# Loading w_in two units per transfer, as rows of 16 KB with the contraction rows permuted to match

### What is the reference?

```
D_MODEL = 2048; SEQ = 256; M_HEADS = 8; A_HEADS = 32; P_HEADS = 8; P_TOPK = 16

def rms_norm(x, w):
    xf = x.astype(jnp.float32)
    y = xf * lax.rsqrt(jnp.mean(xf * xf, axis=-1, keepdims=True) + EPS)
    return (y * w.astype(jnp.float32)).astype(x.dtype)

# per layer
#   xn = RMSNorm(x)
#   xn @ w_in, columns: mLSTM q, k, v, output gate, input and forget gate;
#                       SWA q, k, v; two merge gates
#   branch A: short causal conv + SiLU on q, k; chunkwise mLSTM; per-head norm; gate
#   branch B: sliding-window grouped-query attention with sinks
#   y = sigmoid(g_m) * (h_m @ w_proj_m) + sigmoid(g_a) * (h_a @ w_proj_a)
#   x = x + y @ w_out
#   x = x + PEER(RMSNorm(x))      (product keys 128x128, top 16 of 8 heads)
```

### Which lines change?

For the blocks of w_in (all ahead of `B_PA`) one transfer brings two units, 2 MB, read as 128 rows of 16 KB: partition 64a + r gets rows 2r and 2r + 1 of unit a, so each tile of 128 contraction rows holds every other row of a tile of one unit in partitions 0 to 63, and of one of the next unit in 64 to 127. The tokens are turned in that order (`columns_of`): matmuls with the identity, three for each half of the partitions, in place of three transposes of a whole tile. The norm's weights and the gates' weights are brought into it by matmuls and copies at the start (`place_rows`). The key blocks are put into the stream in pairs. The ring of units grows from 7 to 8; the rings of halves shrink from 5 and 4 to 4 and 3. The units behind w_in are loaded one by one as before. The first tiles wait for two scaled quarters of the tokens, not one.

```diff
--- before.py
+++ after.py
@@ -48,7 +48,7 @@
 UW = D * BLK // P // UPB
 HPB = 2 * UPB
 HW = UW // 2
-RAW, HI, LO, GX = 7, 5, 4, 3
+RAW, HI, LO, GX = 8, 4, 3, 3
 KEY_EVERY = 3
 LO_AHEAD = 2
 B_KAVA, B_KM, B_QM, B_QA, B_O, B_GA, B_GM, B_PA, B_V, B_PA2, B_PM, B_WO, B_PQ, B_END = (
@@ -59,12 +59,18 @@
 
 KEY_FROM = B_QM
 STREAM = []
-KEY_UNITS = [(b, q) for b in (B_KAVA, B_KM, B_KM + 1) for q in range(UPB)]
+KEY_PAIRS = [(b, m) for b in (B_KAVA, B_KM, B_KM + 1) for m in range(UPB // 2)]
 for _b in range(B_QM, B_END):
-    for _q in range(UPB):
-        STREAM.append((_b, _q))
-        if _b >= KEY_FROM and KEY_UNITS and (UPB * (_b - KEY_FROM) + _q) % KEY_EVERY == KEY_EVERY - 1:
-            STREAM.append(KEY_UNITS.pop(0))
+    for _m in range(UPB // 2):
+        STREAM += [(_b, 2 * _m), (_b, 2 * _m + 1)]
+        if KEY_PAIRS and (UPB // 2 * (_b - KEY_FROM) + _m) % KEY_EVERY == KEY_EVERY - 1:
+            _k, _n = KEY_PAIRS.pop(0)
+            STREAM += [(_k, 2 * _n), (_k, 2 * _n + 1)]
+LONG = [b < B_PA for b, _ in STREAM]
+LANDS_ON = [(n - n % 2 if LONG[n] else n) % RAW for n in range(len(STREAM))]
+LANDED = []
+for _n in range(len(STREAM)):
+    LANDED.append(16 * sum(LANDS_ON[i] == LANDS_ON[_n] and not (LONG[i] and i % 2) for i in range(_n + 1)))
 END = {b: 2 * n + 2 for n, (b, _) in enumerate(STREAM)}
 ENDING = {u: b for b, u in END.items()}
 
@@ -202,6 +208,7 @@
         win_bias = const[:, C_WIN:C_WIN + WIN]
         valid, invalid = head_const[:, C_VALID:C_VALID + SEQ], head_const[:, C_VALID + SEQ:C_HALF]
         n1 = small[:, S_N1:S_N1 + KC]
+        n1_turned = qt[:, 0, 0:KC]
         cw = small[:, S_CW:S_CW + 64].rearrange("p (a b) -> p a b", b=4)
         mw = small[:, S_MW:S_MW + 2]
         qk = small[:, S_QK:S_QK + 2]
@@ -233,6 +240,7 @@
         eps_set = sem("eps_set")
         n_sq, n_root, n_scaled = sem("n_sq"), sem("n_root"), sem("n_scaled")
         turned, t_hi, t_lo = sem("turned"), sem("t_hi"), sem("t_lo")
+        rows_picked, rows_placed = sem("rows_picked"), sem("rows_placed")
         wg_hi, wg_lo, gates_mm, gates_out, gates_apart, gates_sb, gates_exp, gates_log, rows_summed, rows_done = (
             sem("wg_hi"), sem("wg_lo"), sem("gates_mm"), sem("gates_out"), sem("gates_apart"), sem("gates_sb"), sem("gates_exp"), sem("gates_log"),
             sem("rows_summed"), sem("rows_done"))
@@ -314,6 +322,12 @@
         def fold_tiles(b):
             return fold_at(b)[:, 0:4 * OWN].rearrange("p (a t) -> p a t", a=4)
 
+        def columns_of(kc, a):
+
+            m, i, j = kc // 8, kc // 4 % 2, kc % 4
+            first = 2 * BLK * m + BLK * a + P * j + i
+            return slice(first, first + P - 1, 2)
+
         def norm_tiles(k):
 
             return range(4) if k == -1 else range(2 * k + 4, 2 * k + 6) if k < KC // 2 - 2 else ()
@@ -333,9 +347,17 @@
                 sp.dma_start(xs[:, n, :], x_seq[:, n, :]).then_inc(x_in[n], 16)
             sp.dma_start(const[:], consts_d).then_inc(const_in, 16)
             for n in range(B_END * UPB):
-                if n >= RAW:
+                u = UPB * STREAM[n][0] + STREAM[n][1]
+                if LONG[n]:
+                    if n % 2 == 0:
+                        if n >= RAW:
+                            sp.wait_ge(lo_made, 2 * (n - RAW + 2))
+                        sp.dma_start(raw[:, n % RAW:n % RAW + 2, :].rearrange("p a f -> p (a f)"),
+                                     units[u:u + 2].rearrange("a (r i) f -> (a r) (i f)", i=2)
+                                     ).then_inc(raw_landed[LANDS_ON[n]], 16)
+                else:
                     sp.wait_ge(lo_made, 2 * (n - RAW + 1))
-                sp.dma_start(raw[:, n % RAW, :], units[UPB * STREAM[n][0] + STREAM[n][1]]).then_inc(raw_landed[n % RAW], 16)
+                    sp.dma_start(raw[:, n % RAW, :], units[u]).then_inc(raw_landed[LANDS_ON[n]], 16)
             sp.wait_ge(out_sum, 1)
             sp.dma_start(out_d, out_sb[:]).then_inc(out_stored, 16)
             sp.wait_ge(out_stored, 16)
@@ -386,7 +408,7 @@
 
             def hi_half(u):
                 n = u // 2
-                act.wait_ge(raw_landed[n % RAW], 16 * (n // RAW + 1))
+                act.wait_ge(raw_landed[LANDS_ON[n]], LANDED[n])
                 if u >= HI:
                     act.wait_ge(half_used, u - HI + 1)
                 act.activation(whi[:, u % HI, :], raw[:, n % RAW, (u % 2) * HW:(u % 2 + 1) * HW], ACT.Copy
@@ -395,7 +417,7 @@
             def turn_hi(kc):
                 act.wait_ge(turned, kc + 1)
                 act.activation(xt[:, kc, 0:SEQ + NEAR], PS[:, 4 + kc % 4, 0:SEQ + NEAR], ACT.Copy,
-                               scale=n1[:, kc:kc + 1]).then_inc(t_hi, 1)
+                               scale=n1_turned[:, kc:kc + 1]).then_inc(t_hi, 1)
 
             act.wait_ge(eps_set, 1)
             act.activation(sd[:, 0:1], eps_t[:], ACT.Sqrt)
@@ -410,7 +432,7 @@
             act.activation(sd[0:NEAR, 2:3], ss[0:NEAR, 2:3], ACT.Sqrt, scale=1.0 / D, bias=eps_t[0:NEAR]
                            ).then_inc(n_root, 1)
             hi_half(0)
-            act.wait_ge(small_in, 16)
+            act.wait_ge(rows_placed, 1)
             for kc in norm_tiles(-1):
                 turn_hi(kc)
             for u in range(1, HI - 1):
@@ -419,7 +441,7 @@
                 hi_half(k + HI - 1)
                 for kc in norm_tiles(k):
                     turn_hi(kc)
-            act.wait_ge(wg_in, 16)
+            act.wait_ge(rows_placed, 2)
             act.activation(wghi[:], wg[:], ACT.Copy).then_inc(wg_hi, 1)
 
             def tick(t):
@@ -635,13 +657,27 @@
         @block.tensor
         def _(pe):
             def turn(kc):
-                pe.wait_ge(n_scaled, kc // 4 + 1)
+                pe.wait_ge(n_scaled, 2 * (kc // 8) + 2)
                 if kc >= 4:
                     pe.wait_ge(t_lo, kc - 3)
-                at = slice(kc * P, (kc + 1) * P)
-                for n in range(2):
-                    pe.transpose(PS[:, 4 + kc % 4, n * P:(n + 1) * P], xs[:, n, at], ident)
-                pe.transpose(PS[:, 4 + kc % 4, SEQ:SEQ + NEAR], xe[0:NEAR, at], ident[0:NEAR, 0:NEAR]).then_inc(turned, 1)
+                for a in range(2):
+                    at, to = columns_of(kc, a), slice(a * P // 2, (a + 1) * P // 2)
+                    for n in range(2):
+                        pe.matmul(PS[to, 4 + kc % 4, n * P:(n + 1) * P], xs[:, n, at], ident, start=True, stop=True)
+                    mm = pe.matmul(PS[to, 4 + kc % 4, SEQ:SEQ + NEAR], xe[0:NEAR, at], ident[0:NEAR, 0:NEAR],
+                                   start=True, stop=True)
+                mm.then_inc(turned, 1)
+
+            def place_rows():
+
+                pe.wait_ge(n_root, 1)
+                for what, bank, src, w in ((small_in, 3, n1, KC), (wg_in, 2, wg[:].rearrange("p k g -> p (k g)"), SEQ)):
+                    pe.wait_ge(what, 16)
+                    for a in range(2):
+                        for i in range(2):
+                            mm = pe.matmul(PS[a * P // 2:(a + 1) * P // 2, bank, i * SEQ:i * SEQ + w], ident[:, i:P:2], src,
+                                           start=True, stop=True)
+                    mm.then_inc(rows_picked, 1)
 
             def products(u):
 
@@ -886,6 +922,7 @@
                     score(B_FIRST)
 
             pe.wait_ge(const_in, 16)
+            place_rows()
             for kc in norm_tiles(-1):
                 turn(kc)
             for u in range(HALVES):
@@ -937,7 +974,7 @@
             def turn_lo(kc):
                 dve.wait_ge(t_hi, kc + 1)
                 for lo, hi, n in ((X_LO, X_HI, SEQ), (X_NEAR + NEAR, X_NEAR, NEAR)):
-                    ins = dve.scalar_tensor_tensor(xt[:, kc, lo:lo + n], PS[:, 4 + kc % 4, hi:hi + n], n1[:, kc:kc + 1],
+                    ins = dve.scalar_tensor_tensor(xt[:, kc, lo:lo + n], PS[:, 4 + kc % 4, hi:hi + n], n1_turned[:, kc:kc + 1],
                                                    xt[:, kc, hi:hi + n].bitcast(F32), ALU.mult, ALU.subtract)
                 ins.then_inc(t_lo, 1)
 
@@ -955,7 +992,22 @@
             step(dve.reciprocal(rs[0:NEAR, 2:3], sd[0:NEAR, 2:3]))
             scale(0)
             scale(1)
-            dve.wait_ge(small_in, 16)
+            dve.wait_ge(rows_picked, 1)
+            for a in range(2):
+                at = slice(a * P // 2, (a + 1) * P // 2)
+                ins = dve.tensor_copy(n1_turned[at].rearrange("p (m i j) -> p i m j", m=2, i=2),
+                                      PS[at, 3, :].rearrange("p (i z) -> p i z", i=2)[:, :, 0:KC]
+                                      .rearrange("p i (m c j) -> p i m c j", m=2, c=2)[:, :, :, a, :])
+            ins.then_inc(rows_placed, 1)
+            dve.wait_ge(rows_picked, 2)
+            for a in range(2):
+                at = slice(a * P // 2, (a + 1) * P // 2)
+                for i in range(2):
+                    ins = dve.tensor_copy(wg[at].rearrange("p (m i j) g -> p i m (j g)", m=2, i=2)[:, i],
```

(4 more changed lines are left out.)

### What does the profiler show before the change?

One profiled execution on the slowest core, in us unless ns is written; L12 is line 12 of the kernel. 1 busy time (PEld: TensorE's weight loads), 2 busy tenths in 40 slices (PEclk: granted clock), 3 DMA queues, 4 the chain that ended last, 5 costly groups with the idle time before them and its releaser, 6 DMA issues.

```text
span 745.9 us, 7309 instructions; the slowest of 8 cores (736.7 to 745.9 us)
## 1 busy us (share of the span) xinstructions
PE 546.4 (73%) x2458; PEld 335.8 (45%) x2458; DVE 553.5 (74%) x721; ACT 416.3 (56%) x550; POOL 94.5 (13%) x77
## 2 busy tenths in 40 slices
PE   0999899999789989997879998997480156300465
PEld 0567688778556656687754454433240000000000
DVE  1899898897989999897879598887899740377200
ACT  3778977787868888886777586776360000000000
POOL 1000000010010000000000000000368733333310
PEclk9999999999989999998979598999695555555555
DMA  8999999999999999999999999999999999999994
GB/s 259 337 291 337 339 336 340 330 333 335 342 335 322 339 339 336 335 333 332 337 331 329 329 316 337 331 343 336 314 313 344 337 344 333 330 335 339 338 341 154
DMA packets 33764, 243.55 MB, mean 327 GB/s; under 512 B 3832, under 2 KB 3848, under 8 KB 4192
## 3 DMA queue, kind: packets, MB, share of 16 engines
q1 hardware_dynamic: 24272, 175.38, 70.5%
q0 software_dynamic: 9456, 67.72, 27.0%
HBM read 242.82 MB, written 0.26 MB: 326 GB/s over the span
## 4 chain that ended last, share of the span: by engine, by line
DMA 35%; PE 33%; DVE 17%; issue 7%; ACT 6%; POOL 1%; SPq 0%; DVEq 0%; ACTq 0%; POOLq 0%
DMA raw<-in_units 11%; DVE wlo L934 11%; DMA gx<-in_expert_u,eidx 11%; DMA gx<-in_expert_v,eidx 8%; PE PS L664 5%; PE PS L674 5%; PE PS L665 4%; PE PS L675 4%; DMA raw<-in_expert_v,eidx 4%; ACT whi L392 4%; PE PS L719 3%; PE PS L659 2%; PE PS L661 2%; PE PS L660 2%; DMA xs<-in_x_seq 2%
## 5 line engine op out<-in xcount | busy, mean ns | idle before, releaser
L934 DVE TENSOR_TENSOR wlo<-raw,whi 128x1024 fp32r<-128x1024 f32 x328 | 389.5, 1232 | 46.5 <-ACT whi L392 23.3
L392 ACT ACTIVATE whi<-raw 128x1024 fp32r<-128x1024 f32 x328 | 333.9, 1053 | 106.4 <-DMA raw<-in_units 40.5
L664 PE MATMUL PS<-whi,xt 128*128 128x512 f32 x288 | 123.1, 427 | 8.4 <-DVE wlo L934 7.7
L913 PE MATMUL PS<-raw,spread 128*32 128x512 f32 x168 | 40.3, 1053 | 110.5 <-DVE spread L1277 89.5
L665 PE MATMUL PS<-wlo,xt 128*128 128x512 f32 x288 | 116.7, 405 | 0.0
L913 PEld LDWEIGHTS PS<-raw,spread 128*32 128x32 f32 x168 | 4.2, 141 | 146.1 <-DVE spread L1277 92.2
L664 PEld LDWEIGHTS PS<-whi,xt 128*128 128x128 f32 x288 | 55.9, 194 | 29.1 <-DVE wlo L934 14.0
L632 ACT ACTIVATE act_g<-act_u,stat 128x16 f32<-128x16 f32 x2 | 0.6, 308 | 121.2 <-DVE raw L1267 121.2
L665 PEld LDWEIGHTS PS<-wlo,xt 128*128 128x128 f32 x288 | 56.1, 195 | 9.3
L1267 DVE SCALAR_TENSOR_TENSOR raw<-raw,xw 128x2048 f32<-128x2048 f32 x22 | 50.0, 2290 | 12.2 <-DMA raw<-in_expert_u,eidx 12.2
L1267 DVE SCALAR_TENSOR_TENSOR gx<-gx,xw 128x2048 f32<-128x2048 f32 x10 | 22.7, 2289 | 45.2 <-DMA gx<-in_expert_u,eidx 45.2
(11 more groups left out here) (238 smaller groups left out, 775.0 us busy)
## 6 DMA issues: line engine op xcount, KB each, us to landing
raw<-in_units SPq DMA_DIRECT2D x164, 1024.0 KB, 14.7
xs<-in_x_seq SPq DMA_DIRECT2D x2, 1024.0 KB, 10.9
xe<-in_x_near SPq DMA_DIRECT2D x1, 512.0 KB, 5.2
const<-in_consts SPq DMA_DIRECT2D x1, 504.0 KB, 13.5
raw<-in_expert_u,eidx POOLq DMA_INDIRECT x22, 28.8
raw<-in_expert_v,eidx POOLq DMA_INDIRECT x21, 28.4
x<-in_x_own POOLq DMA_DIRECT2D x1, 256.0 KB, 8.2
out<-out_sb SPq DMA_DIRECT2D x1, 256.0 KB, 2.0
```

What stands on the lines that cost most here:

```text
L392: act.activation(whi[:, u % HI, :], raw[:, n % RAW, (u % 2) * HW:(u % 2 + 1) * HW], ACT.Copy).then_inc(hi_made, 1)
L664: pe.matmul(PS[:, b % 2, :], x, vh, start=first, stop=False)
L913: mm = pe.matmul(PS[OWN * j:OWN * (j + 1), 0, :], spread[:, a, k, :], gather_buf[m % NB][:, j * BLK:(j + 1) * BLK], start=False, stop=(a = ...
L934: dve.tensor_tensor(wlo[:, u % LO, :], raw[:, n % RAW, (u % 2) * HW:(u % 2 + 1) * HW], whi[:, u % HI, :].bitcast(F32), ALU.subtract).then_ ...
```

### How long did it take before?

| | us |
|---|---|
| time, median of 3 runs | 747.24 (747.03 to 749.17) |
| the profiled execution's own time | 747.83 |
| its span, slowest core | 745.9 |
| spans of the 8 cores | 736.7 to 745.9 |
| PE busy | 546.4 (73%) |
| VectorE busy | 553.5 (74%) |
| ScalarE busy | 416.3 (56%) |
| bytes moved, mean rate | 243.55 MB, 327 GB/s |

### What was predicted before the run?

The prediction took DMA and PE to be at their limit together from 50 to 190 us. Costs of 6 to 13 us, less 3 to 5 us possibly given back, left about 4 us: 751 us, range 737 to 762.

### Did it help?

The edit cost 3.6% of the run time.

The changed kernel takes 773.93 us (median; 770.55 to 790.87) against 746.9 us of the kernel before on the same chip: a ratio of 1.0361, with a 95% interval of 1.0331 to 1.0392, so 27 us slower (746.9 x 0.0361).

The account below looks back on a forecast made before the run.

Parts of the forecast that it names:

- What bounds the kernel there: From 50 to 190 us DMA (334 GB/s) and PE are at their limit together; from 40 to 50 us the ring is full.
- The price of a turned tile: Between the first products, six half-width matmuls add 0.3 to 0.9 us for each of twelve tiles: 4 to 11 us.
- The later landing of a pair: At the start, the first half waits for a landed pair, 1 MB later; the first product moves by 3 us.
- The rings: The eighth unit gives back up to 3 us; smaller rings of halves take slack from busy engines and cost 2 us.
- The gain from 16 KB rows: Faster loading, let show by PE only from 190 to near 285 us: 3% to 5%, giving back 3 to 5 us.
- The sum: Costs of 6 to 13 us, with 3 to 5 us possibly given back; about 4 us of delay stands, 751 us.
- the way to a faster kernel: Half-width matmuls overlap, the start costs nothing, rows lift the first half's rate 4%: 738 us; faster by over 0.3%: 0.32.

### Why was the prediction wrong?

The main cause of the 27 us is the turning of the tokens from rows into contraction rows. With that alone changed in the kernel before, from three transposes to six half-width float matmuls for each tile, it took 755.93 us against 738.43 on the same chip, a ratio of 1.0240; that is two thirds of the measured 1.0361, 17.9 of 27.0 us on 746.9. Taken back out of the changed kernel the turning is worth less: that kernel still took 1.0216 of before, so 10.8 us went. The ring sizes together with the key blocks in pairs make 1.0102, 7.6 us. Put into the kernel before one by one, the two add up to 25.5 us, and the 1.5 us left are within the intervals.

The prediction was 751 us, in a range of 737 to 762. Step by step:

- **What bounds the kernel there, right on the core it was read from.** The prediction said that from 50 to 190 us PE and DMA are at their limit together, that the ring is already full at 40 to 50 us because the turning holds up the products, and that a delay there would stand to the end. It did: the start lost some 20 us of bytes (254 against 339 GB/s over 80 us on core 7), and nothing later made up for them. The full ring was read from core 3, though. From 40 to 50 us DMA had gaps on three of eight cores in the kernel before (shares of 0.92, 0.71 and 0.86); on the other five it was busy (0.97 to 1.02).
- **The price of a turned tile, mis-sized.** This is the step that failed. The prediction took 0.3 to 0.9 us more for each tile and counted twelve of sixteen, 4 to 11 us. The trace after has 2.89 us for a tile at TensorE's lower clock and 1.69 us at the higher one, against 0.91 and 0.51 us in the kernel before: 1.2 to 2.0 us more. Over all sixteen tiles PE spent 36.5 us in place of 13.4, which is 23 us more. The upper end of the estimate, 0.9 us, is about the price of three more transposes (0.91 us): it doubled the number of calls (three to six) and priced a matmul with the identity as a transpose. Such a matmul is two instructions here: the trace counts 192 for 16 tiles of six calls. The Trainium skill names the difference, in "TensorE: Matmul & The Clock Gate", section Terms, where the transpose mode of trn2 is called four times faster for FP32; this case's traces show less: at the lower clock a call over half a tile takes about 0.48 us (2.89 us for six) and a transpose of a whole tile about 0.30 us (0.91 us for three), 1.6 times as much, and the halving doubles that to 3.2 for a tile. The measured factor is what counts; a float matmul with the identity over a whole tile was not run. The four tiles ahead of the first product were left out of the sum without a reason. They moved that product from 23.6 to 31.5 us on core 7, though the pair's first half was there at 22.6 us.
- **The later landing of a pair, right in size but hidden.** The prediction put 3 us on it. With the turning taken back the first product came at 26.9 us in the mean of the cores, 3.7 us late; in the changed kernel the longer turning covers it, and loading the pairs as two separately landing transfers didn't make it faster (1.0416 of before). Two costs on parallel paths were added where only the longer one counts.
- **The rings, too low, and the pairs of key blocks left out.** The prediction gave back up to 3 us for the eighth unit and put 2 us on the smaller rings of halves, from a gain of 1 to a loss of 2 us together. Both sizes changed together cost 2.7 us (742.39 us against 738.43, a ratio of 1.0037); what the eighth unit gives by itself wasn't measured. And the pairing of the key blocks, in the same diff, wasn't priced at all. A half of the mLSTM keys takes 12 products where a query half takes 4 (two tiles of tokens, three products each, for both tiles of weights in a half). Two key units in a row are four such halves. Together with the ring sizes they bring the DMA share from 100 to 250 us down to 0.93 to 0.96 and the rate to 307 to 316 GB/s, where the ring sizes alone leave 0.98 to 1.00 and 325 to 337, and cores 4 to 7 of the changed kernel show 0.95 to 0.99 and 313 to 318. The pairs add about 5 us to the rings' 2.7 (7.6 - 2.7), if the cores whose clock rose late in that run, four of eight, are no part of it; the device time can't tell.
- **The gain from 16 KB rows, absent.** The prediction gave 3 to 5 us back by a higher rate. In a stretch where DMA has no gap (22 to 34 us) the eight cores average 331 GB/s with rows of 16 KB and 330 before, with 8 KB; on another chip they average 338 with 16 KB (the turning taken back) and 337 with 8 KB (each pair in two transfers). So the way to a faster kernel that the prediction named failed in both its parts: the half-width matmuls did not come for nothing, and the rate did not rise.
- **The sum.** Its bounds, 6 to 13 us less 3 to 5, give 1 to 10 us with a middle of 5.5, and the prediction said about 4. That slip is small beside the 23 us of turning.

With the turning taken back and all else of the change kept, the kernel still took 1.0216 of before, 8.5 us more than the 1.0102 of rings and key pairs. The late first product then shows (3.7 us), and five of eight cores ran at TensorE's lower clock until 55 to 57 us and ended 2 to 7 us behind the other three. How the 8.5 us divide between these, the copies at the start and the long rows wasn't measured. So the parts don't add up simply: the slow turning hides the landing, and in the runs with float matmuls no core was still at the lower clock at 46 us.

Left open is whether 16 KB rows are worth a few tenths of a per cent. The changed kernel has 1.0361 (1.0331 to 1.0392), the one with 8 KB rows 1.0416 (1.0392 to 1.0441) or, with the first transfer issued a unit earlier, 1.0354 (1.0309 to 1.0399), each against the kernel before on its own chip; the rates give no reason for a gain. The pairing of the keys was run only with the smaller rings, so how much of it the old rings would absorb wasn't measured.

### What carries over to other kernels?

Before a layout is changed for the sake of a transfer, price what undoes it on the engine that has no idle time, in instructions as they are issued: a float32 matmul with the identity was two instructions where a transpose was one. In a stretch where two engines were both full, heavy units spread singly through the stream left DMA busy (a share of 0.98 to 1.00), and the same units in pairs, with the same small rings, did not (0.93 to 0.96). And the bytes that DMA lost at the start were not regained here, as the stream ran at the rate of its DMA to the end. Last, the price of a cause depends on what stands beside it: the same turning cost 17.9 us put in alone and gave back 10.8 us taken out.

### What did the runs show of the hardware?

The column of the granted clock didn't tell TensorE's level in the first 60 us of these traces. It says 1.00 while a product of 512 columns follows the last after 0.42 to 0.43 us (512 columns in 0.43 us is 1.2 GHz) as well as when it follows after 0.23 to 0.24 us (2.2 GHz by the same sum, so the level of 2.4 GHz): with the turning taken back, core 0 shows 1.00 from 50 to 56 us and from 57 to 60 us, at the two distances. One has to read the distances in the timeline.

The level rose at different times in one and the same kernel. In the kernel before, with transposes between the products, it rose on two cores by 28 us, on five between 29 and 40 us and on one only at 50 us; with transposes and the later first product it rose on five cores at 55 to 57 us, when the last transpose (48 to 49 us) was past. With only the turning changed to matmuls, seven of eight cores were at the higher level by 38 us and the last by 46 us. The Trainium skill, "TensorE: Matmul & The Clock Gate", Part 4: PE-mode transpose, says that the full clock doesn't engage for transpose mode, as it doesn't count as busy in the same way. The traces agree in part: every rise later than 46 us is in a kernel with transposes, but in the kernel before seven of eight cores rose by 40 us with transposes still between the products. The cause wasn't isolated here.

DMA rows of 16 KB in place of 8 KB changed neither the rate (331 against 330 GB/s on one chip, 338 against 337 on another) nor the DMA share when it had work (0.98 to 1.03 from 22 to 34 us on every core of these four runs).
